# Indexer products with the keys' low parts: 64 rows and two heads at a time, over five PSUM banks

### Which function is being tuned?

```python
def indexer_scores(qi, wi, ki):
    dots = jnp.einsum('bthd,bsd->bths', qi, ki).astype(jnp.float32) * (IDX_DIM ** -0.5)
    return jnp.einsum('bths,bth->bts', jax.nn.relu(dots), wi.astype(jnp.float32) * (IDX_HEADS ** -0.5))
...
        sc = indexer_scores(qib, wib, ki)
        sc = jnp.where((key_pos[None, :] <= qpos[:, None])[None], sc, -jnp.inf)
        _, idx = lax.top_k(sc, top)
```

### What does the change do?

For each pair of heads the two products with `ki_hi` are issued behind each other, into two banks. The two with `ki_lo` follow; each takes only the 64 rows that hold the query's high part of its head, rows 0 to 63 for the first and 64 to 127 for the second, and so leaves out the product of the two low parts. Six matmuls of the projection follow each pair instead of three after each step. The steps go around five banks (6, 7, 4, 5, 3); each use of a bank waits for the bank's former use, and the sample's first sums in bank 6 wait for the end of the prompt's steps.

```diff
--- before.py
+++ after.py
@@ -549,9 +549,9 @@
         for r in range(4):
             mixed.append(("R", r, None))
             dense(6)
-        for m in range(NI):
-            mixed.append(("I", m, None))
-            dense(3)
+        for m in range(0, NI, 2):
+            mixed += [("I", m, None), ("I", m + 1, None)]
+            dense(6)
         mixed.append(("B", 0, None))
         dense(60)
         for x in range(2):
@@ -573,6 +573,9 @@
         spread_at = mixed.index(("B", 0, None))
         idx_ring = {e[0:2]: r for r, e in enumerate([e for e in mixed if e[0] in "RITS"])}
         RB = 4 + NI
+        IDX_BANKS = (6, 7, 4, 5, 3)
+        ring_banks = [3, 4, 5, 3] + [IDX_BANKS[r % 5] for r in range(NI)] + [3 + r % 3 for r in range(len(idx_ring) - RB)]
+        ring_before = [max([q for q in range(r) if ring_banks[q] == b], default=-1) for r, b in enumerate(ring_banks)]
         smp_no = {e: r - RB for e, r in idx_ring.items() if e[0] in "TS"}
 
         n_pch = (NPB + 3) // 4
@@ -1217,12 +1220,13 @@
 
             def ring():
                 nonlocal rn
-                if rn >= RB + 3:
-                    pe.wait_ge(sem("smp_ring_free"), rn - 2 - RB)
-                elif rn >= 3:
-                    pe.wait_ge(sem("ring_free"), rn - 2)
+                before = ring_before[rn]
+                if before >= RB:
+                    pe.wait_ge(sem("smp_ring_free"), before - RB + 1)
+                elif before >= 0:
+                    pe.wait_ge(sem("ring_free"), before + 1)
                 rn += 1
-                return bank(3 + (rn - 1) % 3)
+                return bank(ring_banks[rn - 1])
 
             def dense_part(n, j, a, b):
                 kind, layout, u, half, blk = slots[n]
@@ -1269,13 +1273,16 @@
                     if x == 0:
                         pe.wait_ge(sem("ki_split"), 2)
                         pe.wait_ge(*job_kept(len(idx_jobs) - 1))
-                    i, c, h = idx_steps[x]
-                    o = ring()
-                    w, t = min(512, P * (i + 1) - c), P * (i - FIRST_SEL)
-
-                    mm(o[:, 0:w], qi2[:, h, t:t + P], ki_hi[:, 0, c:c + w], start=True, stop=False)
-                    mm(o[:, 0:w], qi2[:, h, t:t + P], ki_lo[:, 0, c:c + w], start=False, stop=True)\
-                        .then_inc(sem("ring_full"), 1)
+                    if x % 2:
+                        i, c, h = idx_steps[x]
+                        w, t = min(512, P * (i + 1) - c), P * (i - FIRST_SEL)
+                        two = [ring()[:, 0:w] for _ in range(2)]
+                        for e in range(2):
+                            mm(two[e], qi2[:, h - 1 + e, t:t + P], ki_hi[:, 0, c:c + w], start=True, stop=False)
+                        for e in range(2):
+                            own = slice(64 * e, 64 * e + 64)
+                            mm(two[e], qi2[own, h - 1 + e, t:t + P], ki_lo[own, 0, c:c + w], start=False, stop=True)\
+                                .then_inc(sem("ring_full"), 1)
                 elif kind == "T":
                     pe.wait_ge(sem(f"idx_pages_sp{x % NPI}"), 16 * (len(SP_PAGES) + len(ACT_PAGES)) * (x // NPI + 1))
                     pe.wait_ge(sem(f"idx_pages_pool{x % NPI}"), 16 * len(POOL_PAGES) * (x // NPI + 1))
@@ -1301,6 +1308,8 @@
                     if p == 0 and c >= 2:
                         pe.wait_ge(sem("idx_sample_kept"), c - 1)
                     pe.wait_ge(sem("smp_ring_free"), smp_no["S", x] + 1)
+                    if x == 0:
+                        pe.wait_ge(sem("ring_free"), RB)
                     r_hi, r_lo, o = rel_hi[x % NREL][:, 0:w], rel_lo[x % NREL][:, 0:w], bank(6 + c % 2)[:, 0:w]
                     w_hi_, w_lo_ = [w_[:, P * p:P * p + P] for w_ in Wd]
                     mm(o, w_hi_, r_hi, start=p == 0, stop=False)
@@ -2084,7 +2093,7 @@
                                                    op1=ALU.add), sem("idx_summed"))
                 elif kind in "TS":
                     n = smp_no[kind, x]
-                    o = bank(3 + (RB + n) % 3)
+                    o = bank(ring_banks[RB + n])
                     dve.wait_ge(sem("smp_high"), n + 1)
                     if kind == "T":
                         run(V.tensor_tensor(kc_lo[x % NKC], o, kc_hi[x % NKC].bitcast(fp32), ALU.subtract),
```

### What does the profiler show before the change?

The page is one execution under the profiler, slowest core; times in us unless marked ns, Lnnn a source line. Parts: engine busy times, 40 slices in busy tenths (PEclk is TensorE's granted clock), DMA queues, the critical chain, the costliest instruction groups (busy, mean ns, idle before and its releaser), DMA issues.

```text
span 1500.1 us, 28877 instructions
## 1 busy us (share of the span) xinstructions
PE 1444.8 (96%) x10644; PEld 1306.9 (87%) x10644; DVE 925.6 (62%) x1670; ACT 494.0 (33%) x916; POOL 524.9 (35%) x548
## 2 busy tenths in 40 slices
PE   8999999999999999999999999988989999998999
PEld 8988999999999999999867666667888998887897
DVE  5348632799999999700176666657984566138222
ACT  5336533122233111112256666662016312333010
POOL 6422252345533223626022222221553354225030
PEclk9999999999999999999999999999989999999999
DMA  7021242132333323121287788864025543223111
GB/s 233 1 85 46 64 132 80 45 102 73 102 118 131 102 73 130 57 71 60 73 299 251 262 289 280 288 215 165 2 86 168 177 149 104 83 79 102 46 36 43
DMA packets 116942, 183.67 MB, mean 122 GB/s; under 512 B 24961, under 2 KB 75202, under 8 KB 116802
## 3 DMA queue, kind: packets, MB, share of 16 engines
q1 hardware_dynamic: 100930, 146.16, 29.2%
q0 software_dynamic: 11264, 34.61, 6.9%
q10 hardware_dynamic: 4608, 1.05, 0.3%
HBM read 147.95 MB, written 33.83 MB: 121 GB/s over the span
## 4 chain that ended last, share of the span: by engine, by line
PE 84%; DVE 7%; ACT 3%; issue 3%; POOL 2%; DMA 0%; ACTq 0%; SPq 0%; DVEq 0%; POOLq 0%
PE PS L1161 32%; PE PS L1238 7%; PE PS L1589 4%; PE PS L1588 4%; PE PS L1587 4%; PE PS L1202 4%; PE PS L1168 3%; PE PS L1381 2%; PE PS L1343 2%; PE PS L1395 2%; PE PS L1373 2%; PE PS L1417 2%; PE PS L1364 2%; PE PS L1443 2%; ACT buf L1873 1%
## 5 line engine op out<-in xcount | busy, mean ns | idle before, releaser
L1161 PE MATMUL PS<-hn_hi,w_two 128*128 128x384 f32 (+1 forms) x1632 | 396.1, 326 | 0.0
L1161 PEld LDWEIGHTS PS<-hn_hi,w_two 128*128 128x128 f32 x1632 | 287.7, 188 | 0.0
L1161 PE MATMUL PS<-hn_lo,w_two 128*128 128x384 f32 (+1 forms) x816 | 266.2, 326 | 0.0
L2104 DVE TENSOR_SCALAR_CACHE_REDUCE buf<-buf,buf 128x384 f32<-128x384 f32 (+6 forms) x224 | 243.4, 1152 | 1.1
L983 POOL TENSOR_TENSOR w_two<-buf,w_two 128x512 fp32r<-128x512 f32 (+1 forms) x153 | 222.3, 1453 | 12.1
L977 POOL CAST w_two<-buf 128x2048 fp32r<-128x2048 f32 (+2 forms) x43 | 75.9, 1766 | 412.0 <-DMA buf<-in_w_in_dram 141.6
L744 POOL DMA_DIRECT2D buf<-in_cache_v_dram x128 | 72.7, 568 | 234.9 <-PE PS L1417 127.4
L1161 PEld LDWEIGHTS PS<-hn_lo,w_two 128*128 128x128 f32 x816 | 153.2, 188 | 0.0
L2161 DVE CUSTOM_DVE_ANT_0 buf<-PS,buf 128x1024 f32<-128x1024 f32 (+7 forms) x64 | 48.5, 758 | 144.6 <-PE PS L1343 109.4
L1873 ACT ACTIVATE buf<-PS 128x512 f32<-128x512 f32 (+4 forms) x200 | 101.6, 508 | 100.1 <-PE PS L1373 65.8
L1587 PE MATMUL PS<-w_two,mix_hi 128*128 128x256 f32 (+1 forms) x352 | 119.9, 341 | 7.1 <-POOL w_two L983 5.2
(11 more groups left out here) (308 smaller groups left out, 2810.1 us busy)
## 6 DMA issues: line engine op xcount, KB each, us to landing
buf<-in_cache_k_dram SPq DMA_DIRECT2D x128, 256.0 KB, 4.7
buf<-in_cache_v_dram POOLq DMA_DIRECT2D x128, 256.0 KB, 4.9
buf<-in_w_in_dram SPq DMA_DIRECT2D x26, 1024.0 KB, 6.0
gates_scratch<-buf SPq DMA_DIRECT2D x40, 544.0 KB, 3.0
buf<-gates_scratch SPq DMA_DIRECT2D x40, 544.0 KB, 4.8
buf<-in_x_prompt_dram SPq DMA_DIRECT2D x16, 512.0 KB, 4.6
out_dram<-buf SPq DMA_DIRECT2D x20, 256.0 KB, 2.2
out_dram<-buf SPq DMA_DIRECT2D x2, 2048.0 KB, 8.0
```

Of the source, the lines that this page charges most:

```text
L1161: last = mm(ps[0:min(w, P), 512 * j:512 * j + tn], wt[:, k, P * half:min(w, P * half + P)], xt_[:, k, t0:t0 + tn], start=m == 0, stop=m == ...
L2104: run(V.tensor_scalar(marks[j][0:r], v, t, None, op, ALU.add, accum_out=CN[0:r, j:j + 1]), ch, wait=j == NJ - 1)
```

### How long did it take before?

| | |
|---|---|
| Median of 3 runs | 1500.03 us (1499.89 to 1501.37) |
| Profiled execution, own time as its span | 1500.1 us |
| TensorE matmul (PE) busy | 1444.8 us, 96% |
| TensorE weight load (PEld) busy | 1306.9 us, 87% |
| VectorE (DVE) busy | 925.6 us, 62% |
| GpSimd (POOL) busy | 524.9 us, 35% |
| ScalarE (ACT) busy | 494.0 us, 33% |
| Chain that ended last, share of PE | 84% |

### What was expected?

The prediction took TensorE to bound the prompt indexer's stage, with time saved reaching the end. Overlapping halves (5 us) plus fewer bank waits (2 us) made about 7 us less: 1493.2 us, between 1489.5 and 1497.5; faster 0.87.

### Faster or slower?

About level: a run takes 0.22% more time than it did.

The change made the kernel slightly slower: 1503.95 us (median of 21 runs, 1499.54 to 1509.54) against 1500.7 us before (21 runs, 1496.90 to 1503.88), a ratio of 1.0022 with a 95% interval of 1.0014 to 1.0031.

The account below looks back on a forecast made before the run.

Parts of the forecast that it names:

- TensorE bounds the stage and its time reaches the end: Prompt indexer, 97 to 172.6 us: TensorE busy 73.01 of 75.60 us, then nearly unbroken, so time saved should reach the end.
- The halves of the array run side by side: Low-part products: paired halves overlap, as in attention scores, where eight 64-row products take 1.99 us against about 4 full-height.
- half of the low products: Prompt indexer: low-part products cost about 15.2 us, of which half, 7.6 us, could go.
- Hence 5 to 6 us less: Low-part products: of 7.6 us that could go, 5 to 6 us saved, as each pair's second half starts later.
- the 7.6 us that could go: Prompt indexer: half of the low-part products' estimated 15.2 us, taking time in proportion to columns.
- a late start of each pair's second half: Low-part pairs: the second half must start a little later, lowering the saving from 7.6 to 5 to 6 us.
- a run of eight 64-row products behind each other: Attention scores: eight 64-row products of 512 columns take 1.99 us, taken as showing that halves overlap.
- About 2 us of TensorE's waits for banks go, by five banks instead of three: Prompt indexer: five banks take perhaps 2 of 7.6 us waiting; the rest stays because ScalarE waits for VectorE's sums.
- the 7.6 us that the forecast named as TensorE's waits: Before the indexer's steps: TensorE waited 7.6 us until ScalarE had emptied a bank.
- The strongest way to the other side: Prompt indexer: halves don't overlap, VectorE's pace sets stage, longer groups cost about 1 us: 1501 us; same 0.10, slower 0.03.
- the forecast's eight: Attention scores: eight 64-row products of 512 columns in 1.99 us, the forecast's evidence that halves overlap.

### Why was the prediction wrong?

The forecast was 1493.2 us, about 7 us less than before: 5 to 6 us from halves of the array that run side by side, and 2 us of TensorE's waits for banks. The measured median rose by 3.2 us, from 1500.7 to 1503.95 us.

The main cause of the slower time: TensorE runs dry each time it goes from products on 128 rows to products on 64 rows, and again on the way back. In the stretch of a pair of 512 columns that costs 0.37 to 0.39 us, and running the two halves together saves only 0.23 us. A pair with its six projection matmuls took 2.13 us instead of 1.99, and there are 40 pairs. With the low parts put back on 128 rows and all else as in the change, the stage (the stretch of the prompt indexer's steps, 75.40 us before the change and 78.18 us after) took 73.46 us and the kernel 1497.16 us: the 64 rows cost 4.72 us of the stage and 6.8 us between the kernels' medians.

Point by point:

- *TensorE bounds the stage and its time reaches the end.* Right. With the low parts on full rows again the stage was 4.72 us shorter and the kernel 6.8 us; with both low products of a pair on the same 64 rows the stage was 7.74 us longer and the kernel 8.1 us (1512.04 us).
- *The halves of the array run side by side.* Right, and in full: with both on the same 64 rows, so that they could not, the stage grew by 7.74 us; the forecast had put half of the low products at 7.6 us.
- *Hence 5 to 6 us less.* This is the step that failed: instead of saving 5 to 6 us the 64 rows cost 4.72. From the 7.6 us that could go the forecast took off only a late start of each pair's second half, which did not come (the two products of a pair lie inside 0.49 us), and it drew the overlap from a run of eight 64-row products behind each other. The way into the 64 rows and the way out were not in the sum. In the timeline after they are, beside the kernel with the low parts on full rows: two high products take 0.56 us to the next start instead of 0.47, the two low ones together 0.42 us where one full product takes 0.23, and the first two projection matmuls 0.46 instead of 0.36. That is 0.09 + 0.19 + 0.10 = 0.38 us for a passage into the 64 rows and back, 40 times, less for the narrow chunks. When every 64-row product stood alone between 128-row ones, with 80 passages and no overlap, the stage took 101.55 us and the kernel 1525.53; with 20 passages, four heads to a group, a group that waited for no bank took 3.87 us against 4.26 for two pairs.
- *About 2 us of TensorE's waits for banks go, by five banks instead of three.* Right in kind. After the change TensorE no longer waits for ScalarE in this stage, and with the low parts on full rows the same five banks and pairs make the stage 1.94 us shorter than before and the kernel 4.1 us (1497.16 against 1501.22 us beside it, ratio 0.9973, 0.9957 to 0.9989); five banks and pairs were not tried apart. But the 7.6 us that the forecast named as TensorE's waits was the sum over two rows, matmuls and their weight loads, whose waits overlap. The waits of PE and of PEld in the stretch from 97 to 175 us of the kernel before (us in total, times, longest):
```profile
PE PS L1276 <- ACT buf L1792: 2.6, 7, 0.7
...
PEld PS L1276 <- ACT buf L1792: 5.0, 8, 1.0
```
- *The strongest way to the other side: the halves don't overlap for rounded operands and VectorE's pace sets the stage, 1501 us.* The other side came, but not that way: the halves overlap, and after the change no wait of PE for another engine is left in the stage.

Signs of the cost stood in the trace before. For the attention's 64-row products (line 1343), which the forecast used as its witness that halves overlap, the view of that line shows, under idle time of its engine:
```profile
  issue: 16.9, 47
```
These are bare waits for "issue" of the kind that the low products now have (10.7 us, 32 times) and that the 128-row products of the indexer before did not have. The sum prices no passage, though, since some of these waits stand inside a run of 64-row products, as this one in the middle of the forecast's eight (793.17 to 795.09 us):
```profile
794.13 0.19 PEld L1343 LDWEIGHTS PS<-buf,buf 64*128 64x128 f32 x2 [0.20 <-issue]
```
A plainer sign stood just ahead of the stage, in the timeline before:
```profile
92.76 0.34 PE L1238 MATMUL PS<-hn_lo,w_two 128*128 128x384 f32 x1
92.94 0.35 PE L1253 MATMUL PS<-buf,buf 72*128 72x72 f32 x3
...
95.65 0.34 PE L1238 MATMUL PS<-hn_lo,w_two 128*128 128x384 f32 x1
95.92 0.19 PEld L1262 LDWEIGHTS PS<-buf,buf 8*64 8x64 f32 x2 [0.25 <-issue]
95.92 0.32 PE L1262 MATMUL PS<-buf,buf 8*64 8x64 f32 x2
```
Behind the same kind of projection matmul, a product on 72 rows starts after 0.18 us and one on 8 rows and 64 columns after 0.27, with a bare wait ahead of its weight load. The 0.09 us more are as much as the way into the 64 rows cost after the change; whether the rows or the columns cost them there was not tried. With four heads to a group the ends were paid once for four products: the 64-row weight loads waited 5.3 us, 16 times, where with pairs they waited 10.7 us, 32 times.

The Trainium skill, page "TensorEngine Tiling (Array Packing)", section "Key Properties", says that a change of the tiling mode, not merely of the tile, drains TensorE. The traces here agree: PEld sits idle 0.36 us ahead of the 64-row loads and 0.24 us behind them. The price, 0.37 to 0.39 us a passage for products of 512 columns, is what these runs show.

### What carries over to other kernels?

Before packing two half-height products into the array, set the saved time (here 0.23 us for two products of 512 columns) against what one passage into 64 rows and back costs (here 0.39 us). A pair among 128-row products lost; a run of four just gained (3.87 us against 3.98 with full rows) where banks were free. When a row is taken as proof that two instructions overlap, look also at what stands ahead of it and behind it, above all at the idle time of the weight loads. And undo the parts of a change one by one: here the deeper ring and the pairs alone gave 0.27% (0.11 to 0.43%; 1497.16 against 1501.22 us), which the 64 rows hid.

### What did the runs show of the hardware that was not expected?

A busy PE can hide the loss: in the stretch from 97 to 172.6 us its busy time rose from 73.01 to 75.60 us while it did 14 matmuls less. What shows the loss is the weight loads' idle time that no other engine ended: 10.7 us ahead of the 64-row loads and 7.3 us ahead of the projection's behind them, 32 times each. Their busy time does not measure it. It fell from 66.34 to 56.77 us, but two 64-row loads of a pair run side by side in 0.19 us, and over the bounds of the stage, with 401 matmuls before and after, that alone is most of the fall from 66.14 to 58.56 us (about 40 x 0.19 = 7.6 us by an estimate from one load's 0.19 us).

With four heads to a group the granted clock fell. From 107 to 111.2 us TensorE was busy 2.44 of 4.20 us, waiting for banks; from 111.2 to 114.8 us the mean granted clock was 0.56, close to the lower of the two levels (1.2 of 2.4 GHz), and three projection matmuls that take 0.52 us at the full clock took 0.96 (111.98 to 112.94 us). The stretch lost nearly half its time so, by an estimate 0.44 x 3.60 = about 1.6 us, on top of the waits themselves. In the other five kernels the granted clock read 1.00 in every stretch of this stage.
